# Attention probabilities scaled by ScalarE copies, and a masked pass that takes a minimum of negated scores

**Profile.** The page is one execution under the profiler, slowest core; times in us unless marked ns, Lnnn a source line. Parts: engine busy times, 40 slices in busy tenths (PEclk is TensorE's granted clock), DMA queues, the critical chain, the costliest instruction groups (busy, mean ns, idle before and its releaser), DMA issues.

```text
span 1585.4 us, 21168 instructions
## 1 busy us (share of the span) xinstructions
PE 1559.8 (98%) x7774; PEld 1117.7 (70%) x7774; DVE 829.9 (52%) x1752; ACT 440.6 (28%) x1021; POOL 419.4 (26%) x330
## 2 busy tenths in 40 slices
PE   8999999999999999999999999999999999999998
PEld 5444445588888888888844444456888888888887
DVE  4699567855653003332467985688466520133334
ACT  5222245224421002310252213452253310032101
POOL 0000001013654324444320000010236534233461
PEclk9999999999999999999999999999999999999999
DMA  6426310123331222212223262110233321222211
GB/s 209 132 69 214 133 54 11 45 85 107 133 133 54 107 103 84 80 57 103 87 78 107 80 222 99 54 54 3 84 134 133 107 106 54 106 96 91 80 53 54
DMA packets 52807, 150.35 MB, mean 95 GB/s; under 512 B 8250, under 2 KB 29506, under 8 KB 39394
## 3 DMA queue, kind: packets, MB, share of 16 engines
q1 hardware_dynamic: 45218, 140.65, 25.6%
q10 hardware_dynamic: 7488, 8.36, 1.6%
HBM read 139.79 MB, written 9.02 MB: 94 GB/s over the span
## 4 chain that ended last, share of the span: by engine, by line
PE 81%; DVE 12%; ACT 2%; DMA 2%; SPq 1%; issue 1%; POOL 1%; DVEq 0%; ACTq 0%; POOLq 0%
PE ps L1063 46%; PE ps L720 17%; PE ps L1001 7%; DVE arena L1643 2%; DVE top L1641 2%; PE ps L873 2%; PE ps L863 1%; PE ps L850 1%; DVE x_feat L1798 1%; PE ps L724 1%; PE ps L959 1%; DVE arena L1875 1%; DVE s_sb L1796 1%; ACT arena L1224 1%; DMA arena<-in_cache_v 1%
## 5 line engine op out<-in xcount | busy, mean ns | idle before, releaser
L720 PE MATMUL ps<-wring,h_feat 128*128 128x512 f32 (+1 forms) x960 | 436.0, 591 | 3.9 <-ACT h_feat L1186 2.3
L720 PEld LDWEIGHTS ps<-wring,h_feat 128*128 128x128 f32 x960 | 171.1, 191 | 176.2 <-issue 161.1
L1063 PE MATMUL ps<-arena,wring 128*128 128x256 f32 (+1 forms) x1280 | 285.8, 382 | 0.3 <-DVE arena L1882 0.3
L1063 PEld LDWEIGHTS ps<-arena,wring 128*128 128x128 f32 x1280 | 243.0, 190 | 37.7 <-DVE arena L1882 1.1
L1063 PE MATMUL ps<-h_feat,wring 128*128 128x256 f32 (+1 forms) x768 | 176.6, 381 | 0.0
L2149 POOL TENSOR_TENSOR wring<-wring,arena 128x512 f32<-128x512 f32 (+1 forms) x48 | 78.8, 1642 | 345.1 <-PE ps L1063 321.8
L1063 PEld LDWEIGHTS ps<-h_feat,wring 128*128 128x128 f32 x768 | 145.9, 190 | 21.6
L1063 PE MATMUL ps<-mix,wring 128*128 128x256 f32 (+1 forms) x512 | 120.2, 383 | 0.7 <-DVE p_sb L1856 0.7
L1063 PE MATMUL ps<-arena 128*128 128x264 f32 x512 | 119.2, 386 | 0.0
L1001 PE MATMUL ps<-mix,wring 128*128 128x256 f32 (+1 forms) x512 | 115.0, 383 | 0.8 <-ACT mix L1285 0.8
L1224 ACT ACTIVATE arena<-ps,rtok 128x512 f32<-128x512 f32 (+3 forms) x128 | 65.5, 512 | 174.0 <-PE ps L720 165.3
(11 more groups left out here) (225 smaller groups left out, 1804.6 us busy)
## 6 DMA issues: line engine op xcount, KB each, us to landing
wring<-in_w_all SPq DMA_DIRECT2D x108, 1024.0 KB, 5.0
arena<-in_cache_k SPq DMA_DIRECT2D x32, 256.0 KB, 5.2
arena<-in_cache_v SPq DMA_DIRECT2D x32, 256.0 KB, 4.3
o_k_out<-arena ACTq DMA_DIRECT2D x2, 1024.0 KB
o_v_out<-arena ACTq DMA_DIRECT2D x2, 1024.0 KB
arena<-in_state SPq DMA_DIRECT2D x2, 1024.0 KB, 4.8
o_rets_out<-arena ACTq DMA_DIRECT2D x2, 1024.0 KB, 9.5
wring<-in_w_idx SPq DMA_DIRECT2D x3, 648.0 KB, 5.7
```

The lines of the kernel that those rows point to most:

```text
L720: last = mm(ps[:, proj_bank(n), 0:width], h_feat[:, k, token_cols(t)], wt, start=(k == 0), stop=(k == KD - 1))
L1063: last = mm(out, a[:, j, :], b, start=(opens(n) and j == 0), stop=(j == nk - 1), skip_group_check=True)
```

**Old kernel.**

| | before |
|---|---|
| median of 3 runs | 1585.12 us |
| profiled execution, own time | 1587.15 us |
| its span | 1585.4 us |
| TensorE busy | 1559.8 us (98%) |
| VectorE busy | 829.9 us (52%) |
| ScalarE busy | 440.6 us (28%) |
| GpSimd busy | 419.4 us (26%) |
| chain that ended last | TensorE 81%, VectorE 12%, ScalarE 2%, DMA 2% |

**Reference program.**

```python
def sparse_attend(q, kg, vg, valid):
    s = jnp.einsum('bthd,btkhd->bthk', q.astype(F32), kg.astype(F32)) * (HEAD_DIM ** -0.5)
    s = jnp.where(valid[:, :, None, :], s, -jnp.inf)
    p = jax.nn.softmax(s, axis=-1)
    return jnp.einsum('bthk,btkhd->bthd', p, vg.astype(F32)).astype(q.dtype)
```

**Modification.** ScalarE, in step i, now also multiplies item i-1's probabilities by the reciprocal of their sum, as a copy in place, after the exponential of item i. VectorE keeps the reciprocal and signals it with a new semaphore, `r_ready`; the transposes wait on `p_ready` as before, which ScalarE now raises. The masked pass on VectorE multiplies by the negated scale itself and takes the minimum, so that its accumulated output is the bias of the exponential, and the small instruction that scaled the maximum goes. The exponential reads the negated, scaled scores with scale -1.

```diff
@@ ScalarE, attend(i)
                     nc.scalar.activation(p_sb[i % P_SLOTS][:, 0:n], s_sb[i % 2][:, 0:n], ACT.Exp,
-                                         bias=neg_mx[:, i % 2:i % 2 + 1], scale=ATT_SCALE,
+                                         bias=neg_mx[:, i % 2:i % 2 + 1], scale=-1.0,
                                          accum_out=rsum[:, i % P_SLOTS:i % P_SLOTS + 1]).then_inc(p_exp, 1)
                     act.wait_ge(p_exp, up(p_exp))
+                if 1 <= i <= NT * NH:
+                    j = i - 1
+                    p = p_sb[j % P_SLOTS][:, 0:(j // NH + 1) * P]
+                    act.wait_ge(r_ready, past(r_ready) + j + 1)
+                    nc.scalar.activation(p, p, ACT.Copy, scale=rinv[:, j % 2:j % 2 + 1]).then_inc(p_ready, 1)
+                    act.wait_ge(p_ready, up(p_ready))
@@ VectorE, masked_max(i)
                 v.tensor_tensor_reduce(out=s_sb[c][:, 0:n], in0=ps[:, 4 + c, 0:n], in1=masks[b],
-                                       scale=1.0, scalar=-3e38, op0=ALU.add, op1=ALU.max, accum_out=mx[:, c:c + 1]).then_inc(dve_step, 1)
-                dve.wait_ge(dve_step, up(dve_step))
-                v.tensor_scalar(neg_mx[:, c:c + 1], mx[:, c:c + 1], -ATT_SCALE, None, ALU.mult).then_inc(att_read, 1)
+                                       scale=-ATT_SCALE, scalar=3e38, op0=ALU.add, op1=ALU.min,
+                                       accum_out=neg_mx[:, c:c + 1]).then_inc(att_read, 1)
@@ VectorE, attend(i)
                     j = i - 1
-                    n, c = (j // NH + 1) * P, j % 2
                     dve.wait_ge(p_exp, past(p_exp) + j + 1)
-                    v.reciprocal(rinv[:, c:c + 1], rsum[:, j % P_SLOTS:j % P_SLOTS + 1]).then_inc(dve_step, 1)
-                    dve.wait_ge(dve_step, up(dve_step))
-                    p = p_sb[j % P_SLOTS][:, 0:n]
-                    v.tensor_scalar(p, p, rinv[:, c:c + 1], None, ALU.mult).then_inc(p_ready, 1)
-                    dve.wait_ge(p_ready, up(p_ready))
+                    v.reciprocal(rinv[:, j % 2:j % 2 + 1], rsum[:, j % P_SLOTS:j % P_SLOTS + 1]).then_inc(r_ready, 1)
+                    dve.wait_ge(r_ready, up(r_ready))
```

More of the change, by code:

```diff
@@ L210 @@
     vrep_mm=1, spt_mm=1, att_mm=32, pt_mm=32, pv_mm=32, as_mm=1, ra_mm=8, su_mm=4, o_mm=4, bt_mm=5, mt_done=16,
-    stat_mm=6, st_mm=168, tok_std=6, proj_read=40, tr_read=19, ts_read=3, dot_read=12, srelu_done=1,
+    stat_mm=6, st_mm=168, tok_std=6, r_ready=32, proj_read=40, tr_read=19, ts_read=3, dot_read=12, srelu_done=1,
     wm_ready=1, sp_exp=2, vrep_ready=2, spt_ready=1, p_exp=32, pt_ready=32, as_read=1, blk_read=4, gate_exp=5,
@@ L322, in build @@
         s_tmp = s_sb[0][:, 0:4 * HD].rearrange("p (h d) -> p h d", d=HD)
-        mx = sb("mx", [P, 2]); neg_mx = sb("neg_mx", [P, 2])
+        neg_mx = sb("neg_mx", [P, 2])
         rsum = sb("rsum", [P, P_SLOTS]); rinv = sb("rinv", [P, 2])
@@ L397, in build @@
         proj_read = sem("proj_read")
+        r_ready = sem("r_ready")
         rope_done = sem("rope_done")
```

**Forecast.** The prediction took TensorE to set the pace: zero from freed VectorE time and the earlier maximum, plus 0 to 2 us over both layers for ScalarE's order. It forecast 1586 us, range 1582 to 1592.

**Outcome.** The kernel needs nearly the same time, 0.17% more.

The kernel after the change took 1587.13 us (median of 20 runs); the kernel before took 1584.59 us (median of 20 runs beside them). The ratio is 1.0017, with a 95% interval of 1.001 to 1.0024: about 2.7 us slower (1.6 to 3.8), within 0.3%. One run of the kernel after, of 3187.16 us at a granted clock of 0.937, counts as slow and is left out of the ratio (the median of the other 19 is 1587.11 us).

What follows compares the result with a forecast made beforehand.

Steps and rivals of the forecast that it cites:

- the freed VectorE: Widest items: 8 x 0.64 = 5.1 us of VectorE a layer goes, already hidden behind TensorE, so zero gain.
- The busy times in the stretch of the widest items: Over 27 us, VectorE goes from 23.97 to about 19 us, ScalarE from 12.87 to about 18.
- 0.84 us of slack: Widest items: ScalarE's transposed copy ends at 255.85, TensorE takes it at 256.69; the new copy was expected nearly to fit.
- The forecast of 0 to 2 us: ScalarE's order at the widest items: the new copy fits or costs a few tenths of a us a tile, both layers.
- priced at 0.63 us for 512 keys: New ScalarE copy within SBUF, sized by its exponential of 512 keys: 8 x 0.63 = 5.0 us for the widest items.
- The earlier maximum: Softmax beside the projections: it only lengthens a lead of two to three steps ahead of the transposes, worth zero.
- The rival that the prediction named: Last 8 steps: ScalarE waits for reciprocals, 0.5 us a step, 8 us, or 1593 us; slower by over 0.3%: chance 0.20.

**Why the prediction was right, and what it missed.**

**No gain from the freed VectorE: right.** The prediction said that TensorE sets the pace in the attention steps and that the VectorE time to be freed was already hidden. VectorE became 35.0 us less busy and the kernel did not become faster. With the same move of work, but ScalarE's evacuations (its copies of finished projection tiles out of PSUM) put ahead of the scaling copies, TensorE ran the timed stretch of each layer, some 463 matmuls beside the attention, in 91.24 and 91.25 us, as before the change (91.24), and the kernel took 0.9997 of the time before (0.9988 to 1.0006). Within that interval the move by itself is worth nothing either way. The busy times in the stretch of the widest items, forecast as about 19 us for VectorE and 18 for ScalarE, came to 19.24 and 18.88.

**The main cause of what was measured.** In the traces the change costs time through ScalarE's order. The scaling copies stand ahead of evacuations of projection tiles. The late evacuation holds a PSUM bank that TensorE needs behind the short tile of the 8 sample tokens: 0.43 us are lost there in each layer, 0.31 of them as idle time. It also makes the rotary work late, and with it a reciprocal, a scaling copy and a transposed copy: 0.21 us in the first layer, 0.15 in the second. With 0.19 us at the next sample tile in the first layer, and 0.05 us in each layer at the value product that ends the timed stretch, this is 1.51 us over both layers, and it vanishes when the evacuation goes first; with every copy made twice the kernel took 1604.22 us. The prediction gave 0 to 2 us for such a loss and named ScalarE's queue as its place.

**The wrong place.** The prediction looked for the loss at the widest items (512 keys), where a transposed copy had 0.84 us of slack. From the trace of the kernel after:

```profile
255.71 0.60 ACT L1260 ACTIVATE pt_sb<-ps 128x512 f32<-128x512 f32 x1
...
256.40 1.09 PE L851 MATMUL ps<-pt_sb,arena 128*64 128x128 f32 x16
```

There it cost nothing: that copy now ends at 256.31 us and TensorE takes it at 256.40, so 0.09 us was left. Almost all of the loss came at narrower items, at and behind the sample tile, where the evacuation of a projection tile is due. The forecast of 0 to 2 us came from one place with a small slack and didn't search the other waits of the same queue; that the size was right although the place was wrong is partly luck.

**The copy was sized too small.** It was priced at 0.63 us for 512 keys, from an exponential of that size within SBUF; it took 0.722. The difference is the scale: that exponential had a constant scale, the copy has one per partition. In the kernel that makes every copy twice, the second, with a constant scale, took 0.630 us. The Trainium skill, ScalarE: Activation LUTs, section What ACT_TABLE_LOAD costs, says that each operand that points to one value per partition adds about 93 ns; 722 - 630 = 92 ns agrees.

**The earlier maximum is not worthless beside the copies.** The prediction said that it only lengthens a lead that was long enough. That held alone: the minimum alone took 0.9997 of the time before. With the copies it mattered: with the old maximum kept and only the scaling moved, the kernel took 1589.86 us, 1.0038 of before, and the timed stretches lost 5.22 us instead of 1.51. The rival that the prediction named, ScalarE held in its order until VectorE has gone through rotary or sigmoid work to the reciprocal, is part of what happens there: at the value product that ends the timed stretch TensorE loses 0.84 us in each layer, behind a copy that waited 1.14 us for a reciprocal. With the full change it loses 0.05 us there.

**What stays open.** The timed runs show a loss of 2.7 us (1.6 to 3.8), the trace 1.51 us in the stretch that was timed. The granted clock on record for each run accounts for most of the difference of about 1.2 us. At a mean clock of 1.000 the runs of the kernel after average 1585.7 us (8 runs) and those of the kernel before, beside the experiments, 1584.1 (10 runs); at 0.999 they average 1587.2 (6) and 1585.6 (8). At equal clock the loss is thus 1.6 us, close to the 1.51 of the trace. The rest goes with a lower clock in more runs of the kernel after: 5 of 19 at 0.998 or less, against 3 of 21. Whether the change brings that about isn't shown. The variant with the evacuation first bounds what else the change can cost: its interval ends at 1.0006, about 1 us.

**What to carry to other kernels.**

Where one engine is always busy, as TensorE is here, moving work between two others that run beside it pays nothing as long as the busy one doesn't wait for them; what it can change is the order in the queue of the engine that receives it. Place the new instruction behind whatever the busy engine waits for next, in each kind of step, since a copy that fits by its busy share (ScalarE at 18.88 of 27 us here) may still stand ahead of an evacuation that is due. An engine's lead can be worth nothing in one version of a kernel and several microseconds in another, so two changes that go together are timed apart and together.

**What was not expected of the hardware.**

A scale per partition made a ScalarE copy within SBUF 92 ns longer for 512 columns (722 against 630 ns) and 93 ns for 128 (402 against 309 ns). From the groups of the kernel with every copy twice, whose line 1275 is the copy with constant scale:

```profile
L1273 ACT ACTIVATE p_more<-p_more,rinv 128x512 f32<-128x512 f32 x4 | 2.9, 722 | 1.3 <-DVE rinv L1679 1.1
L1275 ACT ACTIVATE p_more<-p_more 128x512 f32<-128x512 f32 x4 | 2.5, 630 | 0.1
...
L1273 ACT ACTIVATE p_more<-p_more,rinv 128x128 f32<-128x128 f32 x4 | 1.6, 402 | 0.1
...
L1275 ACT ACTIVATE p_sb<-p_sb 128x128 f32<-128x128 f32 x4 | 1.2, 309 | 0.1
```

The same multiply on VectorE took 486 ns for 512 columns, so the multiply became half as long again when it moved.
